# Recurrence output of a gated delta layer: decay applied per partition after the product instead of to the queries

### What does this kernel compute?

```python
g = cumsum(g within each chunk)
u = t_mat @ vb
w = t_mat @ (kb * exp(g)[..., None])
def step(state, inp):
    v_new = u_c - w_c @ state
    o = (q_c * exp(g_c)[..., None]) @ state + qk_c @ v_new
    g_last = g_c[..., -1]
    k_dec = k_c * exp(g_last[..., None] - g_c)[..., None]
    state = state * exp(g_last)[..., None, None] + einsum('bhcd,bhce->bhde', k_dec, v_new)
    return state, o
```

### What was edited?

The vn products now multiply the unscaled queries by the state into bank 7, each opening its own region. ACT takes bank 7 out behind vn1 with one activation per head, whose scale is a per-partition factor (oq). The o products go to a bank of the ring, and DVE adds oq to them. The jobs g_bc and the product of zeros are gone. The factors come from four products of 16 columns beside the sums of the decay, two over whole chunks and two over the prefix, and one exponential (e_sums). Four orders move: ACT splits the next half ahead of silu of z; the end of the last half stands ahead of the last round; ACT's end of the scalars follows the projection directly; and ACT and DVE do the first g_arg before the schedule begins.

```diff
-        rounds[-4] += [(t0, "g_bc")]
-        rounds[-3] += [(t1, "g_bc")]
...
-RING_JOBS = [j for r in ROUNDS for j in r if j[1] != "o"]
+RING_JOBS = [j for r in ROUNDS for j in r]
...
+            if (n, g) == (HALVES_N - 1, len(KGROUPS) - 1):
+                out.append(("half_end", n))
             if n and r < len(ROUNDS):
                 out.append(("gdn", r))
...
-        out.append(("half_end", n))
+        if n < HALVES_N - 1:
+            out.append(("half_end", n))
...                                                      # act_half_end
-            elif kind == "z":
+            if n + 2 < HALVES_N:
+                act_half_split(act, n + 2)
+            if kind == "z":
                 act.wait_ge(proj_evac, CONV_EVACS + n - 3)
                 act.activation(z[:, n - 10, :], z[:, n - 10, :], ACT.Silu).then_inc(z_silu, 1)
-            if n + 2 < HALVES_N:
-                act_half_split(act, n + 2)
...                                                      # act_scalars_end
+            act.wait_ge(cum_mm, 2)
+            act.activation(e_sums[:, :], banks[7][:, 0:48], ACT.Exp).then_inc(e_ready, 1)
...                                                      # pe_scalars
+            for c in range(2):
+                inside = const("chunk_ones")[:, c * CHUNK:c * CHUNK + 1]
+                pe.matmul(banks[7][:, 16 * c:16 * (c + 1)], inside.to_broadcast([P, P]), tiny["g"][:, :],
+                          start=True, stop=True)
+            for c in range(2):
+                ch = slice(c * CHUNK, (c + 1) * CHUNK)
+                mm = pe.matmul(banks[7][other_half(c), 32:48], tri[:, ch], tiny["g"][:, :], start=True, stop=True)
+            mm.then_inc(cum_mm, 1)
...                                                      # pe_gdn_tile
-            if name == "vn0":
-                pe.wait_ge(consts_bf, 3)
-                if tt:
-                    pe.wait_ge(o_ready, tt)
-                pe.matmul(o_acc, zero_bf[:, :], per_head(ident_bf[:, :]), start=True, stop=False)
+            gdn_bank_free(pe, tt, name)
+            if name == "vn0" and tt:
+                pe.wait_ge(oq_ready, GDN_HEADS * tt)
...
-                    pe.matmul(o_acc[other_half(c), h, :], T4["qe"][s][:, h, ch], state[:, h, :], start=False, stop=False)
+                    pe.matmul(o_acc[other_half(c), h, :], kqv[:, 4 + h, tok], state[:, h, :], start=True, stop=True)
...
-                        mm = pe.matmul(o_acc[other_half(i), h, :], C["qk"][half, q, :], vnew[half, h, :],
-                                       start=False, stop=h == GDN_HEADS - 1)
+                        mm = pe.matmul(o[other_half(i), h, :], C["qk"][half, q, :], vnew[half, h, :],
+                                       start=True, stop=True)
...                                                      # act_gdn
-            elif name == "g_bc":
+            elif name == "vn1":
                 done(act, n, name)
-                act.activation(egbc[n % 2], h4(gbank(n, name)), ACT.Exp).then_inc(egbc_ready, 1)
+                for h in range(GDN_HEADS):
+                    c = 32 + 4 * n + h
+                    act.activation(T4["oq"][n % 2][:, h, :], h4(7)[:, h, :], ACT.Copy, scale=e_sums[:, c:c + 1])\
+                       .then_inc(oq_ready, 1)
...
             elif name == "o":
-                done(act, n, name)
-                act.activation(kqv[:, 8:12, here], h4(7), ACT.Copy).then_inc(o_ready, 1)
                 act.wait_ge(o_ready, n + 1)
...                                                      # dve_gdn_tile
+            elif name == "o":
+                dve.wait_ge(oq_ready, GDN_HEADS * (tt + 1))
+                here = slice(tt * P, (tt + 1) * P)
+                dve.tensor_tensor(kqv[:, 8:12, here], T4["oq"][s], b, ALU.add).then_inc(o_ready, 1)
...                                                      # pool_gdn
-            elif name == "g_bc":
-                pool.tensor_copy(g_last[:, n % 2], ...)
-                pool.tensor_tensor(T4["qe"][n % 2], kqv[:, 4:8, here], egbc[n % 2], ALU.mult).then_inc(qe_ready, 1)
...                                                      # act_mixer
             act_projection(act)
+            act_scalars_end(act)
+            act_gdn(act, 0, "g_arg")
             act.activation(ident_bf[:, :], ident, ACT.Copy).then_inc(consts_bf, 1)
...                                                      # dve_mixer
             dve_projection(dve)
+            dve_gdn(dve, 0, "g_arg")
```

More of the change, by code:

```diff
@@ L374, in build @@
         p_cmp_t = pre_flat[:, 0:8 * P].rearrange("p (n t) -> p n t", t=P)
-        qe2 = cv
+        oq2 = cv
         ident_c = sb("ident_c", CHUNK)[:, :]
@@ L381, in build @@
         hid_k = sb("hid_k", 2 * CMP_PAD)
-        g_last = sb("g_last", 2 * 2 * GDN_HEADS)[:, :].rearrange("p (b h c) -> p b h c", b=2, c=2)
+        e_sums = sb("e_sums", 3 * 16)
         tiny_names = ["apd", "a_abs", "a_exp", "a_ln", "a_max", "g", "eg", "ekd", "rb", "s_kbg", "s_kd", "s_b",
@@ L400, in build @@
         T4 = {}
-        for n, ap in (("kbg", kbg2), ("vb", vb2), ("kdec", kdec2), ("qe", qe2)):
+        for n, ap in (("kbg", kbg2), ("vb", vb2), ("kdec", kdec2), ("oq", oq2)):
             T4[n] = [ap[:, i, :].rearrange("p (h t) -> p h t", h=GDN_HEADS) for i in range(2)]
         wt = [eight(kbg2[:, i, :]) for i in range(2)]
-        egbc = [B["lt"], B["cm0"]]
         cmp_in = [pre[:, :, 0:SEQ], s_cmp.rearrange("p g t h n -> p g (t h n)")]
@@ L524, in build @@
         cmp_done = sem("cmp_done")
-        g_last_ready = sem("g_last_ready")
+        e_ready = sem("e_ready")
         hid_ready = sem("hid_ready")
@@ L560, in build @@
         darg_ready = sem("darg_ready")
-        egbc_ready = sem("egbc_ready")
         decay_ready = sem("decay_ready")
@@ L566, in build @@
         qk_ready = sem("qk_ready")
-        qe_ready = sem("qe_ready")
+        oq_ready = sem("oq_ready")
         c_ready = sem("c_ready")
@@ L2032, in gbank @@
         def gbank(tt, name):
-            return 4 + RING_AT[(tt, name)] % 3 if name != "o" else 7
+            return 4 + RING_AT[(tt, name)] % 3
         def done(eng, tt, name):
@@ L2044, in gdn_bank_free @@
             emptied = {"k_tok": [(k_tok_ready, 2 * t + 2)], "v_tok": [(v_tok_ready, t + 1)],
-                       "g_arg": [(darg_ready, t + 1)], "g_bc": [(egbc_ready, t + 1)],
+                       "g_arg": [(darg_ready, t + 1)], "o": [(o_ready, t + 1)],
                        "rb": [(decay_b_ready, t + 1)], "kk": [(lt_ready, t + 1)],
@@ L2135, in pe_gdn_tile @@
             o_acc = h4(7)
-            if name != "o":
-                gdn_bank_free(pe, tt, name)
-            if name == "vn0":
-                pe.wait_ge(consts_bf, 3)
-                if tt:
-                    pe.wait_ge(o_ready, tt)
-                pe.matmul(o_acc, zero_bf[:, :], per_head(ident_bf[:, :]), start=True, stop=False)
+            gdn_bank_free(pe, tt, name)
+            if name == "vn0" and tt:
+                pe.wait_ge(oq_ready, GDN_HEADS * tt)
             waits = {"uu": [(u_ready, 6 * p + 6), (v_tok_ready, tt + 1)],
-                     "vn0": [(wsb_ready, 2 * p + 2), (state_ready, 2 * tt + 1), (qe_ready, tt + 1)],
+                     "vn0": [(wsb_ready, 2 * p + 2), (state_ready, 2 * tt + 1), (e_ready, 1)],
                      "vn1": [(state_ready, 2 * tt + 2)],
@@ L2159, in pe_gdn_tile @@
                     mm = pe.transpose(o[:, h, :], kqv[:, 8 + h, here], ident)
-                elif name == "g_bc":
-                    mm = pe.matmul(o[:, h, :], tiny["g"][:, scalar].to_broadcast([P, P]), tri,
-                                   start=True, stop=True)
                 elif name == "uu":
@@ L2168, in pe_gdn_tile @@
                 elif name[:2] == "vn":
-                    pe.matmul(o_acc[other_half(c), h, :], T4["qe"][s][:, h, ch], state[:, h, :], start=False, stop=False)
+                    tok = slice(tt * P + c * CHUNK, tt * P + (c + 1) * CHUNK)
+                    pe.matmul(o_acc[other_half(c), h, :], kqv[:, 4 + h, tok], state[:, h, :], start=True, stop=True)
                     mm = pe.matmul(o[ch, h, :], wt[c][:, q, :], state[:, h, :], start=True, stop=True)
@@ L2187, in act_gdn @@
                 act.activation(C["ysb"], h8(gbank(n, name)), ACT.Copy).then_inc(y_copied, 1)
-            elif name == "g_bc":
+            elif name == "vn1":
                 done(act, n, name)
-                act.wait_ge(c_ready, 6 * (n // 2) + 6)
-                act.activation(egbc[n % 2], h4(gbank(n, name)), ACT.Exp).then_inc(egbc_ready, 1)
+                if n >= 2:
+                    act.wait_ge(o_ready, n - 1)
+                    act.wait_ge(o_sq, GDN_HEADS * (n - 1))
+                for h in range(GDN_HEADS):
+                    c = 32 + 4 * n + h
+                    act.activation(T4["oq"][n % 2][:, h, :], h4(7)[:, h, :], ACT.Copy, scale=e_sums[:, c:c + 1])\
+                       .then_inc(oq_ready, 1)
             elif name == "uu":
@@ L2204, in act_gdn @@
                     c = 4 * n + h
```

(21 more changed lines are left out.)

### What does the profiler show before the change?

One profiled execution on the slowest core, in us unless ns is written; L12 is line 12 of the kernel. 1 busy time (PEld: TensorE's weight loads), 2 busy tenths in 40 slices (PEclk: granted clock), 3 DMA queues, 4 the chain that ended last, 5 costly groups with the idle time before them and its releaser, 6 DMA issues.

```text
span 1125.1 us, 20194 instructions
## 1 busy us (share of the span) xinstructions
PE 1088.9 (97%) x8512; PEld 943.1 (84%) x8512; DVE 775.9 (69%) x937; ACT 449.7 (40%) x632; POOL 448.0 (40%) x289
## 2 busy tenths in 40 slices
PE   6899999999999999899999999999999999999997
PEld 5799899988998888777787667888898899989986
DVE  5998479936986566543456377656997489927964
ACT  6543245413444434311223566434443144414432
POOL 0662169505823000313301289523481279307812
PEclk9999999999999999899999999999999999999998
DMA  6234233332323322113102001032233233332322
GB/s 227 75 123 150 75 111 91 134 94 96 103 85 99 107 75 76 38 58 133 39 27 63 27 2 36 22 95 77 74 112 112 82 106 112 115 110 76 103 84 75
DMA packets 34590, 98.45 MB, mean 88 GB/s; under 512 B 3664, under 2 KB 10320, under 8 KB 32848
## 3 DMA queue, kind: packets, MB, share of 16 engines
q1 hardware_dynamic: 34224, 97.26, 26.5%
q10 hardware_dynamic: 288, 0.08, 0.0%
HBM read 95.24 MB, written 2.10 MB: 87 GB/s over the span
## 4 chain that ended last, share of the span: by engine, by line
PE 86%; DVE 8%; ACT 3%; issue 2%; DMA 0%; POOL 0%; DVEq 0%; ACTq 0%
PE bank L593 24%; PE bank L594 24%; PE bank L595 24%; PE bank L2114 3%; PE bank L1900 2%; PE bank L1867 1%; PE bank L1888 1%; DVE hb_lo L717 1%; DVE w_lo L1021 1%; DVE cv L1612 1%; PE bank L2172 1%; DVE w_lo L1098 1%; PE bank L2169 1%; PE bank L1707 1%; DVE x L960 1%
## 5 line engine op out<-in xcount | busy, mean ns | idle before, releaser
L593 PE MATMUL bank<-hb_hi,w_hi 128*128 128x256 f32 x1064 | 295.9, 278 | 6.9 <-DVE w_lo L1021 3.4
L595 PE MATMUL bank<-hb_hi,w_lo 128*128 128x256 f32 x1064 | 295.0, 277 | 0.0
L594 PE MATMUL bank<-hb_lo,w_hi 128*128 128x256 f32 x1064 | 295.0, 277 | 0.0
L593 PEld LDWEIGHTS bank<-hb_hi,w_hi 128*128 128x128 f32 x1064 | 200.7, 189 | 8.9 <-DVE w_lo L1098 4.1
L595 PEld LDWEIGHTS bank<-hb_hi,w_lo 128*128 128x128 f32 x1064 | 200.7, 189 | 0.0
L594 PEld LDWEIGHTS bank<-hb_lo,w_hi 128*128 128x128 f32 x1064 | 200.6, 188 | 0.2
L593 PE MATMUL bank<-act_hi,w_hi 128*128 128x512 f32 (+1 forms) x460 | 180.3, 392 | 10.2 <-DVE w_lo L1034 9.8
L594 PE MATMUL bank<-act_lo,w_hi 128*128 128x512 f32 (+1 forms) x460 | 179.7, 391 | 0.0
L595 PE MATMUL bank<-act_hi,w_lo 128*128 128x512 f32 (+1 forms) x460 | 179.5, 390 | 0.0
L1015 ACT ACTIVATE w_hi<-raw 128x1536 fp32r<-128x1536 f32 (+1 forms) x67 | 108.8, 1623 | 161.6 <-PE bank L595 161.6
L1021 DVE TENSOR_TENSOR w_lo<-raw,w_hi 128x1536 fp32r<-128x1536 f32 (+1 forms) x67 | 159.2, 2376 | 15.9 <-ACT w_hi L1015 15.3
(11 more groups left out here) (312 smaller groups left out, 1718.2 us busy)
## 6 DMA issues: line engine op xcount, KB each, us to landing
raw<-in_gate_up SPq DMA_DIRECT2D x43, 1024.0 KB, 5.4
raw<-in_w_in SPq DMA_DIRECT2D x13, 1024.0 KB, 4.9
raw<-in_down SPq DMA_DIRECT2D x8, 1024.0 KB, 5.2
raw<-in_down SPq DMA_DIRECT2D x16, 512.0 KB, 4.3
raw<-in_down SPq DMA_DIRECT2D x8, 768.0 KB, 4.2
raw<-in_w SPq DMA_DIRECT2D x8, 512.0 KB, 4.0
x<-in_x SPq DMA_DIRECT2D x4, 512.0 KB, 7.5
raw<-in_w_out SPq DMA_DIRECT2D x4, 512.0 KB, 4.6
```

The lines of the kernel that those rows point to most:

```text
L593: pe.matmul(out_ap, wh, xh, start=first, stop=False)
L594: pe.matmul(out_ap, wh, xl, start=False, stop=False)
L595: return pe.matmul(out_ap, wl, xh, start=False, stop=last)
```

### What were the times without the change?

| What | Value |
|---|---|
| Time, median of 3 runs | 1126.64 us (1125.02 to 1127.02) |
| Profiled execution: its own time, its span | 1126.86 us, 1125.1 us |
| PE busy | 1088.9 us, 97% |
| DVE / ACT / POOL busy | 775.9 / 449.7 / 448.0 us |
| Chain that ended last: PE, DVE, ACT, issue | 86%, 8%, 3%, 2% |
| Granted clock, mean; 460 to 470 us; 640 to 650 us | 0.987; 0.66; 0.57 |
| PE busy of 10.00 us in 460 to 470, 610 to 620, 630 to 640 us | 8.62, 8.93, 7.67 us |

### What did the forecast say?

PE was taken to bound the recurrence, with no idle time from 470 to 610 us. Terms 5.4 + 1.4 + 1.0 + 0.4 = 8.2 us gave 1118.4 us, range 1114.0 to 1122.5.

### What happened to the run time?

Change in run time: -0.98%.

The changed kernel took 1114.47 us (median of 4 runs, 1111.72 to 1117.25) against 1126.73 us (4 runs, 1125.02 to 1127.02): a ratio of 0.9902, interval 0.9877 to 0.9926, so 12.3 us less.

What follows compares the result with a forecast made beforehand.

Steps and rivals of the forecast that it cites:

- Work taken from PE counts one for one: In the recurrence PE never idles, so removed work shortens the kernel equally: g_bc about 4.4 us, products of zeros 1.4 us.
- The new products for the factors cost 0.4 us: Four 16-column products added to PE, estimated at 0.4 us, leaving net 5.4 us of PE work saved.
- The first pause shrinks by 1.4 us: Ahead of first k_tok: the wait for g_arg's sum goes, the decay wait inherits most; k_tok 1.4 us earlier.
- The split ahead of silu saves 1.0 us: Before the last z half: with the weight split first, 1 us of PE's 1.07 us vnew wait goes.
- the moved end of the last half 0.4 us: Between last output and attention: silu of 0.61 us leaves the chain, DVE's addition slightly longer than ACT's copy; 0.4 us gained.
- The half clock stays as it is: Half clock behind both pauses (0.66 and 0.57) unchanged, since neither pause disappears; if one did, 2 to 4 us more.
- The strongest way to a slower kernel: DVE's addition in the round delays splits; PE pauses 1.5 us at four tiles; half clock 10 us; 1129.5 us (slower: 0.05).

### Why was the prediction right, and where a term missed?

The main cause is plain: PE was the bound through the recurrence, and the change takes work and waits from it that nothing else could hide. Laid side by side, the products of the two traces show 9.6 us gained in the mixer, where 8.2 us were forecast; the median fell by 12.3 us, from 1126.73 to 1114.47 us, which lies inside the range of 1114.0 to 1122.5 us, but only 0.5 us above its lower end and 3.9 us below the forecast of 1118.4 us. A second round of the changed kernel had 1112.94 us, below the range, against 1125.07 us of the kernel before. That the first median lay inside is in part luck: the rest of the gain came from terms that the forecast did not have.

- *Work taken from PE counts one for one.* It did. Spreading the decay over the partitions was put at 4.4 us and gave 4.0 us; the products of zeros were put at 1.4 us and gave 1.2 us. With the new output alone and no order moved, the mixer gained 5.0 us, and with the orders alone 4.5 us.
- *The new products for the factors cost 0.4 us.* They take 0.75 us of PE, nearly twice that, yet cost next to nothing: with the new output alone PE was 0.75 us later behind them and had 0.65 us back at the pause that follows, whose end DVE sets.
- *The first pause shrinks by 1.4 us, since DVE still splits a weight half ahead of the decay product.* The mechanism was right, with the second wait growing from 1.38 to 2.65 us. The size was 2.0 us, since ACT's split started only 0.5 us later than before (457.20 against 456.67 us) and not 1 us.
- *The split ahead of silu saves 1.0 us, the moved end of the last half 0.4 us.* Measured 1.14 and 0.45 us. The second is worth more than that as part of this change: with the new output alone, PE waited 1.5 us for the last z, where it had waited 0.5 us, because the new addition on DVE then stands ahead of z.
- *The half clock stays as it is, since neither pause disappears.* This step failed. At the first decay one of the two waits went, and the time at half clock behind them fell from 6.8 to 3.4 us, worth 0.77 us; it was 3.4 us in all three traces with the orders moved and 6.8 us in both without. At the start of the attention, five traces with a pause of 1.5 to 1.9 us there had 10.2, 10.2, 6.8, 3.4 us and none. With PE kept busy through both pauses of the changed kernel, no half clock was left in the mixer, and the same work took 1.6 and 4.0 us less than in the first trace of the changed kernel. So a pause can let the clock fall, but not by a fixed amount. For the first decay this is well shown: the clock fell in all five traces with a pause there, and in neither of the two with PE kept busy. For the attention it is less sure, since it did not fall in one trace with its pause. The Trainium skill's page "TensorE: Matmul & The Clock Gate" (Part 1) says that activity is what releases the throttle and that the cost of warming up varies from run to run for the same kernel. The traces here agree with both: the half clock in the mixer went with PE kept busy, and two traces of the changed kernel had 10.2 and 6.8 us of it at the start of the attention.
- *The strongest way to a slower kernel* was that DVE's new addition holds up the weight splits. Between 470 and 620 us PE stayed busy in every stretch of 10 us, and it did not happen.

Of the 12.3 us, 9.6 us are thus shown in the trace, and 0.9 us more came in the second feed-forward, where the same products ran closer together than before. That the remaining 1.8 us of the median are the clock is borne out, not shown run by run: the two traces of the changed kernel differ by 3.6 us, all of it where one of them is at half clock, and with the pauses filled in both kernels, the medians (1120.64 and 1111.29 us) lie 9.35 us apart, each with a spread of over 4 us. How the kernel before came to lie so closely at 1123 to 1127 us in every run stays open.

### What carries over to other kernels?

Where one engine is busy from end to end, removed work and removed waits add up term by term, and a product placed just ahead of a longer wait that another engine ends is nearly free: here 0.65 of 0.75 us came back. A factor that is constant along a partition is cheaper applied to the result as it is taken out of its bank than spread over all partitions by products, which here took 4.0 us of PE. Price a pause of TensorE as its length plus what the clock may add behind it, and give that addition a range and not a single value; at the start of the attention here it was between nothing and 4.0 us.

### What did the runs show of the hardware that was not expected?

At a granted clock of 1.00, the same fp32r products of 256 columns start 113.3 to 113.5 ns apart in some stretches and 117.6 to 118.0 ns in others. The timelines of the second feed-forward, with 21 products between the first and the last line shown, are before

```profile
833.87 0.28 PE L593 MATMUL bank<-hb_hi,w_hi 128*128 128x256 f32 x1
...
836.34 0.28 PE L593 MATMUL bank<-hb_hi,w_hi 128*128 128x256 f32 x1
```

and after

```profile
824.09 0.28 PE L592 MATMUL bank<-hb_hi,w_hi 128*128 128x256 f32 x1
...
826.47 0.28 PE L592 MATMUL bank<-hb_hi,w_hi 128*128 128x256 f32 x1
```

2.47 against 2.38 us. This is the 0.9 us between 827 and 856 us. In the profiled execution of the kernel before with filled pauses the slower spacing lasts from 820 to 1080 us, and that execution took 1125.8 us where the median is 1120.64 us. What sets it, these runs do not show.
